# Moving seven input-projection chunks from the HGRN2 steps into the split front of a hybrid decoder block, with masked copies in place of Pool's adds

### What is the reference?

```python
h = rmsnorm(x, attn_norm[l])
proj = jnp.einsum('bsd,de->bse', h, w_in[l])
hq, hf, hi, hg, nq, kc, vc, ksl, vsl, kwn, vwn, gr = jnp.split(proj, split_at, axis=-1)
y_hg = hgrn2_mixer(hq, hf, hi, hg, lower_bounds[l], hg_out_norm[l])
y_nsa = nsa_mixer(nq, kc, vc, ksl, vsl, kwn, vwn, gr, ...)
y = jnp.concatenate([y_hg.astype(x.dtype), rmsnorm(y_nsa, nsa_out_norm[l])], axis=-1)
x = x + jnp.einsum('bse,ed->bsd', y, w_out[l])
x = x + hier_moe(rmsnorm(x, ffn_norm[l]), ...)
return rmsnorm(x, final_norm)

def hgrn2_mixer(q, f_raw, i, g, lb, out_gain):
    f = lb + (1.0 - lb) * jax.nn.sigmoid(f_raw)
    log_f, k = jnp.log(f), 1.0 - f
    ...
    def step(state, inp):
        qb, kb, vb, lfb = inp
        bcum = jnp.cumsum(lfb, axis=2)
        diff = bcum[:, :, :, None, :] - bcum[:, :, None, :, :]
        decay = jnp.exp(jnp.where(causal, diff, -jnp.inf))
        scores = jnp.einsum('bhtk,bhtsk->bhts', qb, decay * kb[:, :, None, :, :])
        ...
```

### What does the change do?

`EARLY` becomes 13: every full chunk of the projection is a split product ahead of HGRN2, all through the four banks that the front uses. `late_pieces` holds only the four compression pieces, at places 14 and 20 of 36; the tail keeps only the gate columns. The three `w_hi` buffers move from the projection's own columns into the work area, and the lower-bound logits the other way. VectorE writes the first level of each half into `att` as before, and copies each further level into it under the level's mask (`copy_predicated`); the `part` buffers and Pool's adds are gone. Pool rotates the keys and clears their places one after the other as soon as the data is there, and it loads `w2k` and the position tables only after the thirteenth chunk.

```diff
--- before.py
+++ after.py
@@ -29,8 +29,8 @@
 IN_CH = GR0 // NCH
 GATE_CH = IN_CH
 ORDER = [2, 3, 0, 1, 4, 5, 10, 11, 12, 8, 9, 6, 7, GATE_CH]
-CMP_AT = 11
-EARLY = 6
+CMP_AT = IN_CH
+EARLY = IN_CH
 OUT_CH = D // NCH
 PIECE = 2048
 FRONT_SLOTS = 4
@@ -161,8 +161,7 @@
         XH, XL = (over(name, work_at + 4 * (6144 + KC * SEQ * n), KC * SEQ).rearrange("p (c t) -> p c t", c=KC)
                   for n, name in enumerate(("x_hi", "x_lo")))
 
-        WH = [over(f"w_hi{n}", at, PIECE) for n, at in
-              enumerate((proj_at + 4 * NQ0, proj_at + 4 * (IN_COLS + NQ0), work_at))]
+        WH = [over(f"w_hi{n}", work_at + 4 * PIECE * n, PIECE) for n in range(3)]
 
         YH, YL = (over(name, work_at + 4 * (9216 + 8 * SEQ * n), 8 * SEQ).rearrange("p (c t) -> p c t", c=8)
                   for n, name in enumerate(("y_hi", "y_lo")))
@@ -223,7 +222,6 @@
         pair_ready = sem("pair_ready")
         gram_done = sem("gram_done")
         gram_used = sem("gram_used")
-        part_added = sem("part_added")
         hg_out = sem("hg_out")
         hg_saved = sem("hg_saved")
         hg_sq = sem("hg_sq")
@@ -326,11 +324,10 @@
         qT = work[:, 0:1024].rearrange("p (h t) -> p h t", h=4)
         kT = work[:, 1024:2048].rearrange("p (h t) -> p h t", h=4)
         att = [work[:, 2048 + 512 * n:2560 + 512 * n] for n in range(3)]
-        lbl = work[:, 4096:6144].rearrange("p (a c) -> p a c", a=2)
+        lbl = proj[:, NQ0:NQ0 + 2 * HG].rearrange("p (a c) -> p a c", a=2)
         LF = scr[:, 0:2048].rearrange("p (t c) -> p t c", t=T)
         decay = [scr[:, 2048 + 512 * n:2560 + 512 * n] for n in range(2)]
         pair = [scr[:, 3072 + 512 * n:3584 + 512 * n] for n in range(2)]
-        part = [scr[:, 4096 + 512 * n:4608 + 512 * n] for n in range(2)]
         sqt = scr[:, 7680:8192]
         LB = scr[:, 5120:6144]
         OMLB = scr[:, 6144:7168]
@@ -342,7 +339,6 @@
         gates_turned = sem("gates_turned")
 
         STEPS = [("level", tau, n) for tau in range(T) for n in range(NL)] + [("diag", 0, 0), ("diag", 1, 0), ("cross", 0, 0)]
-        ADDS = T * NL
         ktmp = sb("ktmp", 128)
         sums = sb("sums", 16)
         nmx = sb("nmx", 8)
@@ -533,19 +529,13 @@
 
 
 
-        LATE = [("proj", q, i) for q in range(EARLY, CMP_AT) for i in range(PP)]
-        LATE += [("cmp", n, i) for i in range(2) for n in range(2)]
-        LATE += [("proj", CMP_AT, i) for i in range(PP)]
+        LATE = [("cmp", n, i) for i in range(2) for n in range(2)]
 
         TAIL = [("proj", q, i) for q in range(CMP_AT + 1, IN_CH) for i in range(PP)] + [("proj", IN_CH, 0)]
         PLACES = 2 * (len(STEPS) + 1)
 
         def late_pieces(place):
-            dense = PLACES * 3 // 4
-            n = len(LATE) - PP
-            if place < dense:
-                return LATE[place * n // dense:(place + 1) * n // dense]
-            return LATE[n + (place - dense) // 2:][:1] if (place - dense) % 2 == 0 else []
+            return {14: LATE[0:2], 20: LATE[2:4]}.get(place, [])
 
 
 
@@ -589,13 +579,12 @@
                                       ).then_inc(cst_loaded, 16)
                     sp.dma_start(gain[:, KC + 8:2 * KC], nsa_out_norm[0].rearrange("(p c) -> p c", p=P)).then_inc(cst_loaded, 16)
                     sp.dma_start(gain[:, 2 * KC:3 * KC], ffn_norm[0].rearrange("(p c) -> p c", p=P)).then_inc(cst_loaded, 16)
-                if q == CMP_AT:
-                    for i in range(2):
-                        for n, w in enumerate((cmp_w1_k, cmp_w1_v)):
-                            v = w[0].rearrange("(m p) n -> p m n", p=P)
-                            load(CMP_PIECE + 2 * i + n, v[:, 8 * i:8 * i + 8, :], 256)
                 for i in range(PP):
                     load(first_piece(q) + i, win_v[:, 4 * i:4 * i + 4, ch * NCH:(ch + 1) * NCH], NCH)
+            for i in range(2):
+                for n, w in enumerate((cmp_w1_k, cmp_w1_v)):
+                    v = w[0].rearrange("(m p) n -> p m n", p=P)
+                    load(CMP_PIECE + 2 * i + n, v[:, 8 * i:8 * i + 8, :], 256)
             for half in range(2):
                 for ch in range(OUT_CH):
                     for i in range(2):
@@ -663,6 +652,7 @@
                            ).then_inc(lb_loaded, 16)
 
             pool.dma_start(w2v[:, :, :], cmp_w2_v[0].rearrange("(f p) d -> p f d", p=P)).then_inc(w2_loaded, 16)
+            pool.wait_ge(proj_saved, EARLY)
             for u in range(2):
                 pool.dma_start(w2k[:, :, u, :], cmp_w2_k[0].rearrange("(f p) d -> p f d", p=P)).then_inc(w2_loaded, 16)
             for n, w in enumerate((cmp_pos_k, cmp_pos_v)):
@@ -690,8 +680,6 @@
                     pool.wait_ge(side_done, side_of("qu", (1, 1)) + 1)
                     pool.wait_ge(q_roped, 1)
                 pool.wait_ge(k_roped, 4)
-                if k:
-                    pool.wait_ge(part_added, k)
                 c = (NQ0, HF0)[br]
                 pool.memset(PJ[64:128, 0, c:c + HG], 0.0).then_inc(zeros_ready, 1)
                 pool.memset(PJ[0:64, 1, c:c + HG], 0.0).then_inc(zeros_ready, 1)
@@ -699,21 +687,11 @@
 
 
             pool.wait_ge(cst_loaded, CST_LOADS)
-            k = 0
-            for hg in range(2):
-                for n, (kind, tau, lv) in enumerate(STEPS):
-                    if not (kind == "cross" or (kind == "level" and lv == 0)):
-                        pool.wait_ge(gram_used, hg * len(STEPS) + n + 1)
-                        if k:
-                            pool.wait_ge(part_added, k)
-                        pool.tensor_tensor(att[tau], att[tau], part[n % 2], ALU.add).then_inc(part_added, 1)
-                        k += 1
-                    place = hg * (len(STEPS) + 1) + 1 + n
-                    for at, br, tt in ((10, 0, 0), (11, 0, 1), (15, 1, 0), (16, 1, 1)):
-                        if at == place:
-                            rotate_keys(br, tt)
-                    if place in (19, 27):
-                        clear_keys(1 if place == 19 else 0)
+            for br in range(2):
+                for tau in range(T):
+                    rotate_keys(br, tau)
+            clear_keys(1)
+            clear_keys(0)
 
 
             pool.wait_ge(hg_saved, 4)
@@ -762,10 +740,7 @@
             def project(q, i):
                 ch = ORDER[q]
                 if i == 0:
-                    if q == EARLY:
-                        pe.wait_ge(proj_saved, q - 1)
-                    elif q >= 2:
-                        pe.wait_ge(proj_saved, q if q > EARLY else q - 1)
+                    pe.wait_ge(proj_saved, q)
                     if q == CMP_AT:
                         pe.wait_ge(hid_ready, 2)
                 if ch == GATE_CH:
@@ -944,7 +919,6 @@
                     place += 1
 
                 pe.wait_ge(gram_used, len(STEPS) * (hg + 1))
-                pe.wait_ge(part_added, ADDS * (hg + 1))
                 pe.wait_ge(side_saved, SIDE_FIRST if hg == 0 else len(SIDE) - 1)
                 if hg:
                     pe.wait_ge(cmp_ready, 1)
@@ -1758,19 +1732,15 @@
                     if kind == "cross":
                         dve.tensor_copy(att[2], bank[6 + g % 2][:, :]).then_inc(gram_used, 1)
                         return
-                    m = B_GM + (lv if kind == "level" else NL) * 128
-                    first = kind == "level" and lv == 0
-                    if first and hg:
-                        dve.wait_ge(hg_out, 2)
-                    if not first:
-                        adds = sum(1 for s in STEPS[:max(n - 1, 0)] if not (s[0] == "cross" or (s[0] == "level" and s[2] == 0)))
-                        if hg * ADDS + adds:
-                            dve.wait_ge(part_added, hg * ADDS + adds)
-                    elif hg:
-                        dve.wait_ge(part_added, hg * ADDS)
-                    dst = (att[tau] if first else part[n % 2]).rearrange("p (h t) -> p h t", h=4)
-                    dve.tensor_tensor(dst, b, cbf[:, m:m + 128].unsqueeze(1).to_broadcast([P, 4, P]),
-                                      ALU.mult).then_inc(gram_used, 1)
+                    m = cbf[:, B_GM + (lv if kind == "level" else NL) * 128:][:, 0:128].unsqueeze(1).to_broadcast([P, 4, P])
+                    dst = att[tau].rearrange("p (h t) -> p h t", h=4)
+                    if kind == "level" and lv == 0:
+                        if hg:
+                            dve.wait_ge(hg_out, 2)
+                        dve.tensor_tensor(dst, b, m, ALU.mult).then_inc(gram_used, 1)
+                    else:
+                        dve.wait_ge(gram_used, g)
+                        dve.copy_predicated(dst, m.bitcast(mybir.dt.uint16), b).then_inc(gram_used, 1)
 
                 decayed(0)
                 for n in range(len(STEPS)):
```

### Where does the old version spend its time?

One profiled execution on the slowest core, in us unless ns is written; L12 is line 12 of the kernel. 1 busy time (PEld: TensorE's weight loads), 2 busy tenths in 40 slices (PEclk: granted clock), 3 DMA queues, 4 the chain that ended last, 5 costly groups with the idle time before them and its releaser, 6 DMA issues.

```text
span 1626.5 us, 16845 instructions
## 1 busy us (share of the span) xinstructions
PE 1464.1 (90%) x6632; PEld 787.0 (48%) x6632; DVE 464.5 (29%) x726; ACT 320.7 (20%) x536; POOL 80.5 (5%) x90
## 2 busy tenths in 40 slices
PE   6999999999979978999889998889998889998886
PEld 5787555566548866533334442334443335332332
DVE  4752231242356756211111210121220121210113
ACT  5543120123144443111001100001100001100003
POOL 2000113122010020000000000000000000000000
PEclk9999999999999989899999999999999999999998
DMA  8555333243311236899999999999999999999996
GB/s 280 183 199 187 104 104 130 83 147 126 136 52 60 97 112 235 338 399 421 421 421 421 422 421 421 422 421 421 412 421 422 421 422 421 422 421 421 421 416 244
DMA packets 101581, 489.91 MB, mean 301 GB/s; under 512 B 8416, under 2 KB 12720, under 8 KB 52608
## 3 DMA queue, kind: packets, MB, share of 16 engines
q1 hardware_dynamic: 100272, 484.68, 75.0%
q0 software_dynamic: 944, 4.07, 0.9%
q10 hardware_dynamic: 288, 0.07, 0.0%
HBM read 486.70 MB, written 2.10 MB: 301 GB/s over the span
## 4 chain that ended last, share of the span: by engine, by line
PE 62%; DMA 27%; DVE 5%; ACT 2%; issue 2%; POOL 0%; SPq 0%; POOLq 0%; ACTq 0%; DVEq 0%
DMA ring<-in_moe_w_up 25%; PE bank L1174 15%; PE bank L781 12%; PE bank L1230 7%; PE bank L1153 4%; PE bank L743 4%; PE bank L745 4%; PE bank L744 4%; DMA ring<-in_moe_w_down 2%; PE bank L935 2%; PE bank L1212 1%; PE bank L1053 1%; PE bank L905 1%; PE bank L1249 1%; PE bank L1026 1%
## 5 line engine op out<-in xcount | busy, mean ns | idle before, releaser
L1174 PE MATMUL bank<-ring,xg 128*64 128x512 f32 x2048 | 475.4, 597 | 43.8 <-DMA ring<-in_moe_w_up 25.5
L1174 PEld LDWEIGHTS bank<-ring,xg 128*64 128x64 f32 x2048 | 154.5, 137 | 343.2 <-issue 255.0
L1230 PE MATMUL bank<-ring,scr 128*64 128x512 f32 x960 | 222.1, 612 | 30.0 <-DMA ring<-in_moe_w_down 16.9
L781 PE MATMUL bank<-ring,xt 128*128 128x512 f32 x448 | 196.8, 593 | 0.6 <-ACT proj L1340 0.6
L1230 PEld LDWEIGHTS bank<-ring,scr 128*64 128x64 f32 x960 | 74.7, 140 | 161.4 <-issue 155.2
L2066 DVE TENSOR_TENSOR proj<-proj,bank 128x512 f32<-128x512 f32 x120 | 73.1, 681 | 220.8 <-PE bank L1212 220.8
L781 PEld LDWEIGHTS bank<-ring,xt 128*128 128x128 f32 x448 | 83.2, 190 | 95.5 <-issue 94.7
L2052 DVE SCALAR_TENSOR_TENSOR out_lo<-bank,scr,out_hi 128x512 fp32r<-128x512 f32 x64 | 43.9, 745 | 245.2 <-ACT out_hi L1561 228.6
L743 PE MATMUL bank<-w_hi,x_hi 128*128 128x512 f32 x192 | 76.1, 396 | 8.5 <-DVE w_lo L305 8.5
L744 PE MATMUL bank<-w_hi,x_lo 128*128 128x512 f32 x192 | 76.0, 396 | 0.0
L745 PE MATMUL bank<-w_lo,x_hi 128*128 128x512 f32 x192 | 76.0, 396 | 0.0
(11 more groups left out here) (295 smaller groups left out, 1486.3 us busy)
## 6 DMA issues: line engine op xcount, KB each, us to landing
ring<-in_moe_w_gate SPq DMA_DIRECT2D x128, 1024.0 KB, 22.4
ring<-in_moe_w_up SPq DMA_DIRECT2D x128, 1024.0 KB, 23.5
ring<-in_moe_w_down SPq DMA_DIRECT2D x128, 1024.0 KB, 21.8
ring<-in_w_in SPq DMA_DIRECT2D x52, 1024.0 KB, 4.9
ring<-in_w_out SPq DMA_DIRECT2D x16, 1024.0 KB, 5.5
scr<-in_x SPq DMA_DIRECT2D x2, 1024.0 KB, 6.1
ring<-in_cmp_w_k SPq DMA_DIRECT2D x2, 1024.0 KB, 5.4
ring<-in_cmp_w_v SPq DMA_DIRECT2D x2, 1024.0 KB, 5.5
```

The costliest lines, as they stand in the source:

```text
L781: last = pe.matmul(proj_bank(q, tau)[:, :], XT[:, c, tau * P:(tau + 1) * P], slot(first_piece(q) + i, NCH)[:, c % 4, :], start=c == 0, sto ...
L1174: last = pe.matmul(bank[w][64 * u:64 * u + 64, :], xg[:, c, (2 * i + u) * SLOTS:(2 * i + u + 1) * SLOTS], expert_slot(k)[:, cc * NCH:(cc + ...
L1230: last = pe.matmul(bank[2 + n][64 * u:64 * u + 64, :], hT[:, c, 64 * u:64 * u + 64], expert_slot(k)[:, n * NCH:(n + 1) * NCH], start=c == ...
```

### How fast was the old version?

| | |
|---|---|
| time, median of 3 (lowest to highest) | 1632.93 us (1629.24 to 1632.94) |
| the profiled execution: its time, its span | 1628.67 us, 1626.5 us |
| busy PE / DVE / ACT / POOL | 1464.1 / 464.5 / 320.7 / 80.5 us |
| front with split products | from about 21 to 156.8 us |
| HGRN2 with the late pieces in it | 156.8 to 421.7 us |
| tail, attention, output projection, routing | 421.7 to about 650 us |
| expert layer | about 650 us to the end |

### What was predicted before the run?

The prediction took TensorE to bound the kernel up to the end of the attention block; 157 - 165 - 25 + 17 = -16 us gave 1616 us, range 1602 to 1633.

### Faster or slower?

The edit saved 1.5% of the run time.

The changed kernel takes 1604.94 us (median of 4 runs, 1604.23 to 1605.93) where the kernel before takes 1631.09 us (4 runs, 1627.29 to 1632.94). The ratio is 0.9847, with a 95% interval of 0.9833 to 0.9861: 1.5% faster, 26 us. The profiled executions have spans of 1602.4 and 1626.5 us.

A forecast was written before the change was run, and what follows sets the result against it.

The forecast's parts named there:

- TensorE sets the pace up to the attention: Up to the end of the attention block: TensorE busy 82.83 of 84 us in the front, 255.99 of 269.4 over HGRN.
- 24 pieces of 6.87 us leave the HGRN2 steps, and 25 us leave the tail: 24 float32 pieces leave the HGRN steps, 165 us; the thirteenth chunk leaves the tail, counted as 25 of 37 us.
- Seven chunks cost 157 us in the front: Ahead of HGRN: seven added chunks of 96 products, 0.233 us each, take 22.4 us per chunk, 157 us in all.
- 17 us of hidden work of VectorE and ScalarE come into view: In HGRN without pieces: rotations, key copies and compression work surface, estimated at 17 us; plain steps lose little.
- Pool's adds are off TensorE's path, and a masked copy costs what a masked product did: In the HGRN steps: Pool's adds do not hold up TensorE; a masked copy takes 0.69 us, like the masked product.
- The way to a slower kernel, a masked copy of twice the length or a lower clock: In the bare steps: either adds some 25 us over 32 masked steps, giving 1642 us; chance of a slower kernel 0.13.

### Why was the prediction right, and what it had wrong?

The cause of the gain is the form of the product. One piece of weights is 8 block products of 128x512. As plain float32 matmuls, two records each, TensorE needs 6.87 us for it, as three float32r matmuls each 5.44 us: the evictions of the long front follow each other every 21.76 us, four pieces apart, and those of plain chunks every 27.47. Seven chunks save 40 us by it. With the same seven chunks in the same place but plain, the kernel took 1645.9 us (one run) against 1604.9, 41 us more, and the whole difference lay in the front. The place alone does not pay: that kernel was 15 us slower than the kernel before, because work that had been hidden behind the pieces comes into view. What split pieces would give among the HGRN2 steps was not tested.

**TensorE sets the pace up to the attention.** Right. The front keeps TensorE busy for 252.4 of 254 us, and 52 split pieces in place of 24 brought no new limit: VectorE needs 2.29 us for each, ScalarE 1.92, TensorE 5.44.

**24 pieces of 6.87 us leave the HGRN2 steps, and 25 us leave the tail.** Right. HGRN2 shrank by 149 us, 16 less than the 165 of the pieces, and the stretch from the first compressed scores to the last compressed output went from 43.2 to 18.0 us.

**Seven chunks cost 157 us in the front.** Too large; the thirteenth chunk's eviction came 151 us after the sixth's of the kernel before. The prediction divided a window of 84 us by the 360 matmuls in it, 0.233 us each. The starts lie 0.2267 us apart where the stream is steady, 96 of these are 21.76 us, and seven chunks are 152.3. The window held 1.2 us of idle time, and in it every third piece took 5.62 us in place of 5.44; with the `w_hi` buffers moved none does. The rest, from 152.3 to 151, is that the first six chunks were through 1.4 us earlier than before. The 6 us between 157 and 151 are most of the 8 us by which the predicted sum, -16, missed the 24 us between the spans of the two traces.

**17 us of hidden work of VectorE and ScalarE come into view.** The size was right, in part by luck: HGRN2 without its pieces took 265.9 - 165 = 101 us before and 117 us after. The estimate named rotations, key copies and compression work, and took the plain steps to lose little. TensorE's idle time accounts for half of it: it went from 13.4 to 21.2 us, and of that the waits for VectorE's decayed factors went from 6.6 to 12.6 us, in the steps themselves. The other half is TensorE's own busy time, 96.0 us after and 252.5 - 165 = 87.5 before, which the estimate did not have. The granted clock averaged 0.94 over the 117 us, so that some 14 us ran at 1.2 GHz in place of 2.4, where the kernel before had 1.00; that is at most 7 us of it. In one execution with unused matmuls in the waits the clock was 1.00 and TensorE's own work 90.4 us. Whether the filling did that stays open, as the granted clock differs between executions of one kernel, and a gain of the whole kernel was not settled.

**Pool's adds are off TensorE's path, and a masked copy costs what a masked product did.** Right for the kernel before: with the masked copies alone it took 1628.2 us against 1631.0, a ratio of 0.9995 (0.9976 to 1.0015). The copy takes 0.73 us where the product took 0.69. But the prediction took this over to the bare steps, and gave the masked copies no value there, which was wrong. In the bare steps the second half of the change is worth 13 us: with Pool's adds, and its key rotations among them, back in the changed kernel it took 1618.2 us. Pool is no bottleneck there either; its adds, each reading two SBUF operands, stretch VectorE's instructions that also read two, from 451 to 596 ns and from 692 to 1644 ns, and VectorE is now in TensorE's chain. The sign was in the trace of the kernel before, where that last instruction already took 1407 ns. The 17 us held only because the second half of the change came along; with the adds left in, HGRN2 took 127.7 us, 27 more than the 101.

So the gain of 26 us adds up from the form, -41 us between the two kernels, and the move into the front, which costs 15 us over the kernel before with the masked copies and about 28 without them, an estimate from adding the 13 us.

**The way to a slower kernel, a masked copy of twice the length or a lower clock.** The copy took 0.73 us, not twice 0.69. The clock did fall in HGRN2, but by 0.06, which is at most 7 us and not 25.

### What carries over to other kernels?

Where a small product stream was used to fill gaps between the steps of a dependent chain, price both halves on their own: what the stream costs as a dense block in its cheapest form, and what the chain costs bare. Here the dense form saved 41 us and the bare chain gave 15 back. An engine that is off the path while fillers cover the chain can matter once they are gone, so look for instructions of VectorE that lengthen beside Pool's before calling Pool's work free. Take a matmul rate from the spacing of starts in a steady stretch, not from a window divided by its matmuls, which counts idle time and slow stretches in.

### What did the hardware show that I had not expected?

The same VectorE product of 128x512 with both inputs in SBUF took 0.69 us alone and 1.64 us beside an add of Pool, while a product that read PSUM took 0.69 us in the middle of such adds.

In the kernel before, every third piece of the split front took 5.62 us in place of 5.44, always with its `w_hi` in the same one of three buffers. With the buffers at other places none did.

TensorE's granted clock fell in HGRN2 of the changed kernel: to 0.72 over the 12 us behind the end of the dense front, in which it was busy for 9.2 us, and to 0.90 and 0.89 over 397 to 410 and 410 to 424.9 us, behind 12 us in which it was busy for 7.5 and had waits of 0.5 to 1.5 us. Between these, over 320 to 385 us, it was busy for 54 of 65 us and had 1.00. How much of the lower clock appears differs between executions: the same steps behind the plain front have 0.97 over the whole, and the kernel with Pool's adds back has 1.00 over the same 12 us behind the front, with TensorE busy for 8.4 of them.

```profile
307.70:320.00 12.30, 9.17 (x54) 8.27 (x55) 4.88 (x8) 5.32 (x8) 9.56 (x20) 0.72 0.29 97
...
385.00:397.00 12.00, 7.52 (x60) 6.88 (x58) 11.62 (x22) 3.10 (x6) 0.51 (x1) 0.97 0.02 7
397.00:410.00 13.00, 13.00 (x104) 12.63 (x103) 6.54 (x16) 7.08 (x16) 1.39 (x2) 0.90 0.01 1
410.00:424.90 14.90, 12.13 (x93) 11.57 (x90) 7.94 (x13) 4.20 (x7) 0.00 (x0) 0.89 0.01 1
```

```profile
308.00:320.00 12.00, 8.42 (x67) 7.33 (x66) 5.32 (x12) 5.59 (x9) 2.43 (x4) 1.00 0.33 100
```
